# Linear attention with two heads' state in one 128x128 block, and the output norm's squares summed by ScalarE's accumulator

### What is the reference?

```python
def step(state, inp):                                   # one chunk of tokens
    qi, ki, vi, gi = inp
    b = jnp.cumsum(gi, axis=2)
    b_last = b[:, :, -1:, :]
    o_inter = jnp.einsum('bhtk,bhkv->bhtv', qi * jnp.exp(b), state)
    ...
    o_intra = jnp.einsum('bhts,bhsv->bhtv', scores, vi)
    k_dec = ki * jnp.exp(b_last - b)
    state = state * jnp.exp(b_last[:, :, 0, :, None]) + jnp.einsum('bhsk,bhsv->bhkv', k_dec, vi)
    return state, o_inter + o_intra
...
o_g = gla_chunked(q_g, k_g, v_g, log_a)
o_g = rms_norm(o_g, gla_out_norm[i]).reshape(B, S, GLA_WIDTH) * jax.nn.silu(g_r)
```

### What does the change do?

- The state of a pair becomes 128x128: each head's 64x128 block stands in its own 64 rows, and the zero blocks are gone. Its advance is one VectorE instruction over 128 partitions instead of two over 64.
- The product of queries and state, one with 256 columns before, becomes two with 64 rows of contraction and 128 columns; the state's update, one with 256 columns, becomes two with 64 output rows and 128 columns. Both updates are issued between the two heads' outputs, and the second head's outputs wait for the first's to be complete.
- ScalarE squares the two heads separately and sums each in its accumulator. VectorE's reduction of the squares, and the semaphore behind it, are gone; GpSimd waits for ScalarE, and the sums and means have two slots.

```diff
@@ -1201,11 +1201,11 @@
         gain = sb("gain", [P, 1])
         causal = sb("causal", [P, P])
         reset, low, mag, b, diff, expn, dec = (first.reset, first.low, first.mag, first.b, first.diff, first.expn, first.dec)
-        state = sb("state", [P, 2, 2 * GDV])
+        state = sb("state", [P, 2, GDV])
         st = sb("st", [P, 4, P])
         kdt = sb("kdt", [P, 2, P])
         o_sq = sb("o_sq", [P, 2 * GDV])
-        o_ss, o_ms, o_rs = sb("o_ss", [P, 2]), sb("o_ms", [P, 2]), sb("o_rs", [P, 2, 2])
+        o_ss, o_ms, o_rs = sb("o_ss", [P, 2, 2]), sb("o_ms", [P, 2, 2]), sb("o_rs", [P, 2, 2])
         on = sb("on", [P, 2, CH, 2 * GDV])
         banks = c.banks("gla_ps", ctx)
         PIECES = 2 * (3 * D // NCOL)
@@ -1227,8 +1227,7 @@
         scored, st_ready, st_used = sem("scored"), sem("st_ready"), sem("st_used")
         kd_turned, kdt_ready, update_ready, state_ready = (
             sem("kd_turned"), sem("kdt_ready"), sem("update_ready"), sem("state_ready"))
-        o_squared, o_summed, o_rstd, o_done = (
-            sem("o_squared"), sem("o_summed"), sem("o_rstd"), sem("o_done"))
+        o_squared, o_rstd, o_done = sem("o_squared"), sem("o_rstd"), sem("o_done")
         turned, hi_ready, lo_ready = sem("turned"), sem("hi_ready"), sem("lo_ready")
         block = ctx.enter_context(nc.Block())
 
@@ -1322,11 +1321,13 @@
                     nc.gpsimd.tensor_tensor(ks[u % 2][:, dst], kk, src, ALU.mult).then_inc(k_used, 1)
 
             def chunk(n):
-                pool.wait_ge(o_summed, n + 1)
-                step(nc.gpsimd.tensor_scalar(o_ms[:], o_ss[:], 1.0 / GDV, EPS, ALU.mult, ALU.add))
+                pool.wait_ge(o_squared, 2 * (n + 1))
+                if n >= 2:
+                    pool.wait_ge(o_rstd, n - 1)
+                step(nc.gpsimd.tensor_scalar(o_ms[:, n % 2], o_ss[:, n % 2], 1.0 / GDV, EPS, ALU.mult, ALU.add))
                 if n >= 2:
                     pool.wait_ge(o_done, n - 1)
-                nc.gpsimd.tensor_tensor(o_rs[:, n % 2], o_ms[:], c.minus_half[:, 0:2], ALU.pow).then_inc(o_rstd, 1)
+                nc.gpsimd.tensor_tensor(o_rs[:, n % 2], o_ms[:, n % 2], c.minus_half[:, 0:2], ALU.pow).then_inc(o_rstd, 1)
 
             for n in range(CHUNKS):
                 for w, i in due(n):
@@ -1395,8 +1396,13 @@
             def square(n):
                 act.wait_ge(st_used, 2 * (n + 1))
                 if n:
-                    act.wait_ge(o_summed, n)
-                nc.scalar.activation(o_sq[:], banks[3 + n % 2][:, 0:2 * GDV], ACT.Square).then_inc(o_squared, 1)
+                    act.wait_ge(o_squared, 2 * n)
+                if n >= 2:
+                    act.wait_ge(o_rstd, n - 1)
+                for hd in range(2):
+                    cols = slice(GDV * hd, GDV * (hd + 1))
+                    nc.scalar.activation(o_sq[:, cols], banks[3 + n % 2][:, cols], ACT.Square,
+                                         accum_out=o_ss[:, n % 2, hd:hd + 1]).then_inc(o_squared, 1)
 
             def out(u, i):
                 h, p = UNITS[u]
@@ -1499,17 +1505,8 @@
                 h, p = UNITS[u]
                 dve.wait_ge(update_ready, n + 1)
                 dve.wait_ge(st_used, 2 * (n + 1))
-                for hd in range(2):
-                    rows, cols = slice(64 * hd, 64 * hd + 64), slice(GDV * hd, GDV * (hd + 1))
-                    last = nc.vector.scalar_tensor_tensor(
-                        out=state[rows, p, cols], in0=state[rows, p, cols], scalar=dec[rows, u % 2, i:i + 1],
-                        in1=banks[6][rows, cols], op0=ALU.mult, op1=ALU.add)
-                last.then_inc(state_ready, 1)
-                dve.wait_ge(o_squared, n + 1)
-                if n:
-                    dve.wait_ge(o_rstd, n)
-                nc.vector.tensor_reduce(out=o_ss[:], in_=o_sq[:].rearrange("p (h n) -> p h n", h=2), op=ALU.add,
-                                        axis=AX.X).then_inc(o_summed, 1)
+                nc.vector.scalar_tensor_tensor(out=state[:, p], in0=state[:, p], scalar=dec[:, u % 2, i:i + 1],
+                                               in1=banks[6][:, 0:GDV], op0=ALU.mult, op1=ALU.add).then_inc(state_ready, 1)
 
             def finish(n):
                 u, i = divmod(n, CH)
@@ -1614,21 +1611,26 @@
                     pe.wait_ge(state_ready, n)
                 else:
                     pe.wait_ge(ready0, 1)
-                nc.tensor.matmul(banks[6][:, 0:2 * GDV], kdt[:, n % 2], vv, start=True, stop=True)\
-                    .then_inc(update_ready, 1)
-
+                halves = [(hd, slice(64 * hd, 64 * hd + 64), slice(GDV * hd, GDV * (hd + 1))) for hd in range(2)]
                 if n >= 2:
                     pe.wait_ge(o_done, n - 1)
                 ob = banks[3 + n % 2]
-                nc.tensor.matmul(ob[:, 0:2 * GDV], qs[par][:, NQ, tok], state[:, p], start=True, stop=True,
-                                 skip_group_check=True)
-                for hd in range(2):
+
+                def attend(hd, rows, cols):
                     m = 2 * n + hd
+                    nc.tensor.matmul(ob[:, cols], qs[par][rows, NQ, tok], state[rows, p], start=True, stop=True,
+                                     skip_group_check=True)
                     pe.wait_ge(st_ready, m + 1)
-                    last = nc.tensor.matmul(ob[:, GDV * hd:GDV * (hd + 1)], st[:, m % 4],
-                                            vv[:, GDV * hd:GDV * (hd + 1)], start=False, stop=True,
+                    nc.tensor.matmul(ob[:, cols], st[:, m % 4], vv[:, cols], start=False, stop=True,
+                                     skip_group_check=True).then_inc(st_used, 1)
+
+                attend(*halves[0])
+                for hd, rows, cols in halves:
+                    last = nc.tensor.matmul(banks[6][rows, 0:GDV], kdt[:, n % 2, rows], vv[:, cols], start=True, stop=True,
                                             skip_group_check=True)
-                    last.then_inc(st_used, 1)
+                last.then_inc(update_ready, 1)
+                pe.wait_ge(st_used, 2 * n + 1)
+                attend(*halves[1])
 
             def out(u, hd):
                 pe.wait_ge(o_done, (u + 1) * CH)
```

### What did one profiled run look like?

The page is one execution under the profiler, slowest core; times in us unless marked ns, Lnnn a source line. Parts: engine busy times, 40 slices in busy tenths (PEclk is TensorE's granted clock), DMA queues, the critical chain, the costliest instruction groups (busy, mean ns, idle before and its releaser), DMA issues. The chain is left out here.

```text
span 2282.8 us, 32447 instructions
## 1 busy us (share of the span) xinstructions
PE 2170.4 (95%) x11964; PEld 1825.5 (80%) x11964; DVE 1420.7 (62%) x2298; ACT 1031.3 (45%) x2107; POOL 1032.8 (45%) x851
## 2 busy tenths in 40 slices
PE   6899887999999999999998999999999899999798
PEld 5799746988888888888887878888888688888676
DVE  5555685872687776587676352245411888888655
ACT  5444444881532223334434253333211677777542
POOL 4433252552245555565571144322110677777451
PEclk9999888999999999999999999999999999999899
DMA  5355666442034443653430213366546554361242
GB/s 158 88 162 146 197 232 185 116 118 74 24 125 152 153 152 139 217 184 111 150 118 19 65 37 111 111 208 207 176 138 180 138 147 125 101 145 50 91 131 88
DMA packets 236078, 300.81 MB, mean 132 GB/s; under 512 B 63592, under 2 KB 139768, under 8 KB 235920
## 3 DMA queue, kind: packets, MB, share of 16 engines
q1 hardware_dynamic: 230160, 292.45, 43.2%
q10 hardware_dynamic: 5760, 6.29, 0.8%
HBM read 199.03 MB, written 91.25 MB: 127 GB/s over the span
## 5 line engine op out<-in xcount | busy, mean ns | idle before, releaser
L3923 DVE TENSOR_REDUCE da_low_score<-da_scores 128x1 f32<-128x1280 f32 x128 | 190.2, 1487 | 21.2 <-PE da_scores L3785 21.2
L3904 POOL TENSOR_TENSOR da_prob<-da_prob 128x1280 f32<-128x1280 f32 x64 | 188.5, 2946 | 5.3
L3853 ACT ACTIVATE da_prob<-da_scores,da_low_score 128x1280 f32<-128x1280 f32 x128 | 170.4, 1331 | 13.0 <-DVE da_low_score L3923 12.8
L3902 POOL TENSOR_SCALAR da_prob<-da_prob,da_ratio 128x1280 f32<-128x1280 f32 x64 | 85.7, 1340 | 162.5 <-DVE da_ratio L3931 162.5
L3785 PE MATMUL da_scores<-da_k_hi,da_q 128*128 128x512 f32 (+1 forms) x384 | 148.7, 387 | 5.9 <-ACT da_prob L3853 3.5
L2655 POOL TENSOR_TENSOR rm_w_lo<-rm_stage,rm_w_hi 128x512 fp32r<-128x512 f32 x56 | 76.4, 1374 | 136.1 <-ACT rm_w_hi L2740 136.1
L3785 PE MATMUL da_scores<-da_k_lo,da_q 128*128 128x512 f32 (+1 forms) x384 | 131.5, 358 | 0.0
L3938 DVE TENSOR_TENSOR da_aT_lo<-da_turn,da_aT_hi 128x512 fp32r<-128x512 f32 (+1 forms) x192 | 109.0, 596 | 21.7 <-ACT da_aT_hi L3862 19.9
L3862 ACT ACTIVATE da_aT_hi<-da_turn 128x512 fp32r<-128x512 f32 (+1 forms) x192 | 94.1, 529 | 50.0 <-PE da_turn L3799 49.6
L3817 PE MATMUL da_turn<-da_aT_hi,da_v_hi 128*128 128x256 f32 x320 | 98.4, 307 | 19.2 <-DVE da_aT_lo L3938 14.8
L2675 POOL TENSOR_TENSOR rm_w_lo<-rm_stage,rm_w_hi 128x512 fp32r<-128x512 f32 x56 | 82.8, 1508 | 54.8 <-ACT rm_w_hi L2812 54.8
(11 more groups left out here) (617 smaller groups left out, 7137.0 us busy)
## 6 DMA issues: line engine op xcount, KB each, us to landing
rm_stage<-in_w_mlp_up SPq DMA_DIRECT2D x32, 512.0 KB, 5.0
rm_stage<-in_da_w_in SPq DMA_DIRECT2D x64, 256.0 KB, 3.3
gla_ada_w<-in_ada_w SPq DMA_DIRECT2D x12, 1024.0 KB, 8.7
inner_S<-up_spare SPq DMA_DIRECT2D x48, 256.0 KB, 2.1
up_spare<-in_w_mlp_down SPq DMA_DIRECT2D x12, 1024.0 KB, 6.9
rm_stage<-inner_S SPq DMA_DIRECT2D x48, 256.0 KB, 3.0
da_k_hi<-dk_hi SPq DMA_DIRECT2D x32, 320.0 KB, 7.7
da_k_lo<-dk_lo SPq DMA_DIRECT2D x32, 320.0 KB, 9.5
```

What stands on the lines that cost most here:

```text
L3853: nc.scalar.activation(prob[:, n % BUF, z], scores[z][:, 0:K], ACT.Exp, scale=-1.0, bias=low_score[:, n, z:z + 1], accum_out=sums[:, n, z: ...
L3904: nc.gpsimd.tensor_tensor(p0, p0, p1, ALU.add).then_inc(prob_ready, 1)
L3923: nc.vector.tensor_reduce(out=low_score[:, n, z:z + 1], in_=scores[z][:, 0:K], op=ALU.min, axis=AX.X).then_inc(low_score_ready, 1)
```

### How fast was the old version?

| | value |
|---|---|
| median time of three runs | 2283.43 us |
| time of the profiled execution | 2284.61 us |
| span of the profile | 2282.8 us, 32447 instructions |
| TensorE matmul (PE) busy | 2170.4 us, 95% |
| TensorE weight load (PEld) busy | 1825.5 us, 80% |
| VectorE (DVE) busy | 1420.7 us, 62% |
| ScalarE (ACT) busy | 1031.3 us, 45% |
| GpSimd (POOL) busy | 1032.8 us, 45% |
| mean granted TensorE clock | 0.977 of full |
| chunks of the changed stage, first to last start of the state's product | 276.9 to 363.2 us of the span |

### Did it help?

The edit hardly moved the run time (+0.23%).

The changed kernel takes 2289.66 us (median of 19 runs, 2284.62 to 2297.77) against 2283.64 us for the kernel before in the same runs (19 runs, 2281.27 to 2287.51). The ratio is 1.0023, 95% interval 1.0016 to 1.003: it is slower by a little (the whole interval lies above 1), and 2277.5 us was forecast.

A forecast was written before the change was run, and what follows sets the result against it. In the linear attention VectorE and TensorE were taken to hold the pace in turns. About 8 us gained (6.8 us plus part of a wait), less about 1 us on TensorE and a little, gave about 6 us: 2277.5 us, range 2270.5 to 2283.5.

The forecast's parts named there:

- VectorE's side: Linear attention: VectorE loses 16 reductions (6.7 us) and half of 32 state advances (5.5 us), 12.2 us, 0.76 us per chunk.
- the nine chunks: Linear attention: chunks where VectorE also prepares the next unit; only there its saving counts, 9 x 0.76 = 6.8 us.
- ScalarE's two squares: Linear attention: two 128-column squares for one of 256 (374 ns) cost about nothing, as ScalarE stood 18.2 us waiting before them.
- TensorE's term: Linear attention: same columns streamed, two more pairs of narrow products and one self-wait, 0.15 us per chunk, about 1 us back.
- the seven chunks that TensorE holds: Linear attention: the chunks in which TensorE's added 0.15 us each counts, about 1 us together.
- The rival that the prediction named: Linear attention's TensorE: two more narrow products at 302 ns add 0.6 us per chunk, 9.7 us; about 2286 us; slower 0.10.

### Why was the prediction wrong?

**The main cause.** The change splits the product of queries and state, one on all 128 rows of TensorE's array, into two on 64 rows that stand alone between products on the full array. With this split alone added to the kernel before, and the order of products that it brings, that kernel took 2297.48 us against 2283.08 us, a ratio of 1.0059 (1.0044 to 1.0074), about 13.5 us. With these products alone put back on all 128 rows the changed kernel took 2277.86 us, a ratio to the kernel before of 0.9966, in place of the 1.0023 measured for the change. (That form is a probe and of no use otherwise: each head's output takes in the other head's state.) What VectorE and ScalarE gain is about 8 us, what TensorE loses about 13, and the difference is near the measured 6 us (2289.66 against 2283.64 us).

**VectorE's side came out as forecast.** The prediction took 6.7 us of reductions and 5.5 us of advances off VectorE and put the gain at 6.8 to 8 us, as only the chunks that VectorE holds, nine of sixteen, would turn it into time. One advance over 128 partitions took the 343 ns that were expected. With the 64-row products away, the other changes brought 2285.59 to 2277.86 us, 7.7 us. That the sum fits does not show that the nine chunks do: which chunks gave the gain is not shown. With the sums in ScalarE's accumulator alone, all else as before, the kernel went from 2284.51 to 2279.49 us, so that ScalarE's two squares at 269 ns, each with a 198 ns accumulator read behind it, left no cost that shows, as forecast.

**The step that failed is TensorE's term.** The prediction said that TensorE streams as many columns as before and put the narrow products, with weight loads of their own and a wait of TensorE on itself, at 0.15 us per chunk, to be paid in the seven chunks that TensorE holds: about 1 us. The columns are as many, but the outputs of a chunk went from 1.41 to 1.94 us at the full clock and from 2.71 to 3.38 us at half of it, so 0.53 and 0.67 us more per chunk. Neither the number of narrow products nor the wait was the reason: the same six with the same wait, all on the full array, took 1.51 us in front of a product of the modulation, where the kernel before took 1.51 us and the changed kernel 2.01 us. The prediction counted columns and instructions and left out the rows of the array on which a product stands, though the diff shows `state[rows, p]` as an operand of 64 rows among operands of 128.

How the cost arises is seen at the score product that follows each state product and is the same in the changed kernel and the probe with the state products on the full array. Behind such a state product its weight load began 0.10 us ahead of the product itself, while the one before still ran; behind a 64-row product it began only with it, and its slot from start to start was 0.42 instead of 0.32 us. The state product's own slot was 0.41 instead of 0.32 us. The Trainium skill, page "TensorEngine Tiling (Array Packing)", section "Key Properties", says that "Changing tiling mode (not just tile) drains the TensorE"; it gives no price. The trace agrees as far as the lost overlap goes, and the updates on 64 columns show the same at their edge: the score product in front of them took 0.32 us, against 0.23 us where the updates too stood on the full array. But the updates then took 0.37 instead of 0.45 us, and in sum their half of the array's columns cost 0.12 us per chunk (1.63 against 1.51 us). How the 0.2 us of a state product and its score product divides between the drain (the engine running empty at a change of shape) and the half-array product itself stays open: with the products ordered by shape the kernel took 2290.01 us, but that order also laid open a wait of TensorE on itself, 0.25 us in each chunk, and the form without this wait was not tried.

**A part of the cost goes with the clock, which the prediction did not have.** With the state products on the full array the outputs took 1.56 us at the full clock and 2.79 us at half of it (276.20 to 278.99 us of that trace). In the profile of the changed kernel five chunks ran at half the clock and eleven at the full one, so the 64-row products made its outputs longer by 5 x 0.59 + 11 x 0.38 = 7 us, by estimate, where taking them out gained 13. The rest fits more time at TensorE's lower level, 1.2 GHz instead of 2.4. The median of the mean clock was 0.974 in the nineteen executions of the changed kernel and 0.970 with the 64-row products added to the kernel before; the kernel before showed 0.977 in 17 other executions, and with the state products on the full array it was 0.979. The time of the changed kernel follows its clock from execution to execution: 2285.39 us at 0.976, 2295.62 and 2297.77 us at 0.969. That is 10 to 12 us for 0.007, or some 1.6 us per 0.001, and by this estimate the step from 0.977 to 0.974 is about 5 us of the 6. Executions at the same clock bear it out: at 0.975 five of the changed kernel took 2284.62 to 2288.07 us, and three of the kernel before 2284.51 to 2288.04 us.

It stays an estimate. A longer stage and a lower clock go together, and no run held the clock fixed while the products changed; the nearest is the pair of profiles with the same granted clock of 0.82 over the stage, 89.5 us in the changed kernel and 81.3 us with all six products on the full array. Nor do the first chunks tell the reason. There, from 276 to 300 us, the granted clock was 0.84 before and 0.65 after, but the faster probe with the state products on the full array was nearly as low (the third figure from the end):

```profile
276.00:300.00 24.00, 22.78 (x296) 14.13 (x293) 18.89 (x36) 11.57 (x34) 12.98 (x13) 0.68 1.02 376
```

Its clock rose afterwards, to 1.00 from 300 to 322 us, where the changed kernel had 0.69. Why the kernels with 64-row products spend more time at the lower level is not shown.

**Where it lands.** VectorE's freed time turned into waiting for TensorE: in front of the state's advance it stood 14.4 us instead of 8.5 us for the last product of the chunk, in 11 chunks instead of 5, and 11.3 us instead of 5.8 us for the scores. By this count TensorE held more chunks than the seven of the prediction. The stage from first to last state product went from 86.3 to 89.5 us in the two profiles.

**The rival that the prediction named** looked at the right engine: TensorE, at the whole 302 ns per added narrow product, 0.6 us per chunk, for about 2286 us. Its mechanism, more products, was not what acted. That its 0.6 us lies so near the measured 0.53 to 0.67 us is luck: 302 ns is the mean length of one record, records overlap and a product has two, and from start to start the two score products of a chunk took 0.44 us together (281.68 to 282.12 us). The measured 2289.66 us lies beyond the rival's 2286, which had no term for the clock; but a slower time deserved more than the 0.10 that it was given.

### What carries over to other kernels?

Here, cutting the zero half out of a block-diagonal operand halved a product's rows, not its time. The 32 products on 64 rows, each alone between full-array ones, cost about 13 us, more than twice the 5.5 us that the advances saved on VectorE. Before compacting an operand of TensorE, check which rows and columns of the array each product in the sequence uses, and price the stretch from product start to product start at both clock levels; keep the wide product with its zeros where VectorE's part of the gain can be had without it, as the accumulator's 5 us could.

### What did the runs show that was not expected?

- Products on half of the array's columns (128 by 64, the updates) cost little among full ones, 1.63 against 1.51 us per chunk; their weight loads are shorter, 0.20 us for four (318.33 us in that trace) against 0.53 us. Products on half of its rows (64 by 128) with the score product behind them add 0.2 us each in the changed kernel and 0.3 us each in the kernel before.
- TensorE's rows filled 16.00 of 16 us from 276 to 292 us in the changed kernel and the granted clock stayed at 0.50, the lower level; in the kernel before they filled 12.48 of the 16 us and the clock rose, to 0.76 in the mean. A stretch that looks full in the rows is no sign of the upper clock.
- An accumulator output of ScalarE is an instruction of its own behind the square, 198 ns for 128x1.
